# Sample attention of a hybrid decoder step: scores of two key groups in alternation, all groups turned first, w_uv as the moving side

## The chip, the cores and the metric

The kernel runs on all 8 cores of one Trainium2 chip. Each core holds the whole trunk for its own part of the prompt's 512 tokens and for one of the 8 sample requests; the cores exchange nothing. The metric is the device time in microseconds (us) of the slowest core. A run is compared by its time; the profile is of one execution, and it shows the span of each core from its first to its last instruction.

## The reference, cut to what matters

Layer 0 of two is multi-head latent attention (MLA), with 16 heads, a latent of 256 values and a rotary part of 32. For the one new token of a request, the sample attention goes over 4096 cached keys:

```
q_lat  = einsum("bthn,chn->bthc", q_nope, w_uk)
s_past = einsum("bthc,bkc->bhtk", q_lat, ckv_past) + einsum("bthr,bkr->bhtk", q_pe, kpe_past)
p      = softmax(concat([s_past, s_new]) * scale)
o_lat  = einsum("bhtk,bkc->bthc", p[past], ckv_past) + einsum("bhtk,bkc->bthc", p[new], c_kv)
o      = einsum("bthc,chv->bthv", o_lat, w_uv).reshape(B, T, 16 * 64)
return o @ w_o
```

The cached keys lie in pages that a table names. The prompt's own MLA attention stands before this in the kernel, `o @ w_o` for prompt and sample together behind it, and then the first MLP, the dilated attention of layer 1 and its MLP.

## The kernel before, in words

Every engine has one program written out by hand in its order, and engines meet at semaphores only. TensorE (PE) does the matmuls, VectorE (DVE) and ScalarE (ACT) the work on their results, GpSimd (POOL) the page gathers and the low halves of split weights, and SyncE's queue (SP) issues the other transfers.

The 4096 keys of a request are gathered by POOL in four groups of 1024 (`gather`), a row of 8 keys to a partition. A group is `gat[:, n, :]`: 2304 values to a partition, 8 times 256 latent values and 8 times 32 rotary ones. Two groups are a unit, so there are two units.

- `turn_group(n)` on DVE transposes group n in 32x32 blocks into `KT[n]` (L1508). Group 1 is turned when the prompt's last values are done (`output_ready`), and groups 0 and 2 beside them; group 3 comes after `row_max(0)`.
- `gather_scores(n)` on PE (L807 to L817) multiplies nine slices of 256 columns with the queries `qbd` (128x64 stationary each). Group n writes 64 partitions of the unit's bank: the even group of a unit the lower half, the odd one the upper half. All nine slices of one group come ahead of the next group's. A matmul on f32 stands as two records in the trace.
- `row_max(u)` (L1557, L1558) takes the maximum of each row of a unit on DVE, `spread_max(u)` (L821) brings the maxima of the rows of one head together through PE, `over_rows(u)` (L1563) reduces them, and `unit_exp(u)` on ACT (L2074) makes the exponentials.
- `turn_probs(u)` (L1567) turns them back on DVE, and `place_probs(u)` on ACT (L2083) copies four pieces of 64x128 into a cleared tile `pfin[u]`, in which each key slice has its own 32 columns.
- `unit_values(u)` on PE (L831) multiplies them with the latents, 16 matmuls of 256 columns in four column groups of 32. DVE and PE then combine the units by their maxima (L851, `low`, `wts`, `pick`), L861 adds the two units' latents, and DVE makes `olat` (L1595): 16 heads of 256 values.
- L870 to L876 multiply `olat` with `w_uv`: for each of 8 tiles of 128 outputs, `w_uv` is the stationary side and the 16 heads' `olat` the moving side, 16 columns wide. Of the 16 columns of a tile the two that belong to its heads are kept (L1602), into `oS`. ACT and POOL split `oS` into high and low parts, and `linear(KC, 2, MC, h_out, QUERIES)` starts, the output projection (L491, L492, L495).

`keep_busy(n)` puts n matmuls of 128 columns into an unused bank; nothing reads their results. SP issues the load of `w_uv` (L1254) when `unit_values(0)` has used `gat[:, 0]` (`group_summed`), whose room it takes, and behind it the last chunk of `w_omla` and the first of the MLP's weights (L1198). On DVE the order around the change is:

```python
row_max(0)
turn_group(3)
dve.wait_ge(tile_low, splits[0])
over_rows(0)
for i in range(2):
    dve.memset(pfin[i], 0.0)
turn_probs(0)
row_max(1)
over_rows(1)
turn_probs(1)
```

and ACT does `unit_exp(0)`, `place_probs(0)`, `unit_exp(1)`, `place_probs(1)`. Behind L2206 on POOL stand the low parts of the first two `w_omla` chunks in this stretch, 128x2048 each.

## Time and profile before

| | us |
|---|---|
| three runs | 762.85, 789.91, 761.5 |
| median | 762.85 |
| the profiled execution's own time | 765.2 |
| span of its slowest core (core 2) | 763.4 |
| spans of its cores | 747.8 to 763.4 |
| busy on core 2: PE | 709.6 (93%) |
| DVE | 455.6 (60%) |
| ACT | 320.4 (42%) |
| POOL | 223.8 (29%) |

The busy share is an average over all stages. The sample attention is a short stretch, from about 213 to 245 us on core 2; ahead of it lie the projections and the prompt's attention, behind it everything else. Core 2 is the slowest core and the one whose lines are read here, unless another is named. The granted clock of PE is given as a share of its full speed.

### The profile page before, as it was taken

To read this page: it belongs to the slowest core of one execution; us is meant where nothing else is said; L and a number is where in the kernel's file an instruction comes from. 1 tells how busy PE (TensorE), PEld (TensorE's weight loads), DVE (VectorE), ACT (ScalarE), POOL (GpSimd) and SP (SyncE) were. 2 spreads that over 40 slices of the span, in tenths; PEclk is the share of its full clock that TensorE was granted. 3 is DMA by queue.
4 is the path that set the end of the run, shared out by engine and by line. 5 is a ranking of instruction groups with operands and counts; after the bars stand their busy time and mean duration, and the time that the engine had idled before them with its cause. 6 is when DMAs were issued, how large, how long until landed. Compare 5 with 4: busy or idle time off the path is not lost.

```text
span 763.4 us, 11347 instructions; the slowest of 8 cores (747.8 to 763.4 us)
## 1 busy us (share of the span) xinstructions
PE 709.6 (93%) x4681; PEld 633.0 (83%) x4681; DVE 455.6 (60%) x669; ACT 320.4 (42%) x520; POOL 223.8 (29%) x123
## 2 busy tenths in 40 slices
PE   3699999999799989999999999997898988999996
PEld 3697777676468989999999999997898976878885
DVE  3758666564361587762336764543545756689984
ACT  6234356454431634342324334231222316697751
POOL 1524323122250169754226754020224200000000
PEclk9599999998599999999999999999999999999999
DMA  8501212051604158999676444309644539899940
GB/s 234 163 23 38 60 30 60 30 173 56 193 1 166 57 193 246 248 247 247 190 244 215 141 155 164 111 32 291 222 154 179 164 143 317 285 328 336 338 184 28
DMA packets 22677, 127.61 MB, mean 167 GB/s; under 512 B 3710, under 2 KB 4871, under 8 KB 10002
## 3 DMA queue, kind: packets, MB, share of 16 engines
q1 hardware_dynamic: 21858, 122.17, 50.7%
q0 software_dynamic: 768, 4.72, 1.9%
q8 instruction: 37, 0.61, 0.3%
q14 instruction: 14, 0.11, 0.1%
HBM read 123.12 MB, written 14.75 MB: 181 GB/s over the span
## 4 chain that ended last, share of the span: by engine, by line
PE 79%; DVE 7%; DMA 5%; ACT 4%; issue 2%; another core or an unknown queue 1%; POOL 1%; SPq 1%; DVEq 0%; ACTq 0%
PE ps L491 15%; PE ps L495 15%; PE ps L492 15%; PE ps L721 4%; PE ps L1140 4%; DMA wraw<-in_w_qkv 4%; PE ps L1104 3%; PE ps L503 2%; PE ps L735 2%; PE ps L767 2%; PE ps L1145 2%; PE ps L1108 2%; DMA wraw<-in_w_dkv 1%; PE ps L815 1%
## 5 line engine op out<-in xcount | busy, mean ns | idle before, releaser
L2206 POOL TENSOR_TENSOR whl<-wraw,whl 128x2048 fp32r<-128x2048 f32 (+5 forms) x56 | 116.5, 2103 | 205.9 <-ACT whl L1869 189.9
L1869 ACT ACTIVATE whl<-wraw 128x2048 fp32r<-128x2048 f32 (+3 forms) x69 | 75.3, 1133 | 106.1 <-PE ps L495 51.5
L491 PE MATMUL ps<-hA,whl 128*128 128x260 f32 (+2 forms) x352 | 104.9, 300 | 7.7 <-POOL whl L2206 4.5
L492 PE MATMUL ps<-hA,whl 128*128 128x260 f32 (+2 forms) x352 | 103.7, 297 | 0.0
L495 PE MATMUL ps<-hA,whl 128*128 128x260 f32 (+2 forms) x352 | 101.0, 297 | 0.0
L491 PEld LDWEIGHTS ps<-hA,whl 128*128 128x128 f32 x352 | 68.2, 194 | 8.4 <-POOL whl L2206 4.9
L492 PEld LDWEIGHTS ps<-hA,whl 128*128 128x128 f32 x352 | 68.1, 193 | 0.0
L495 PEld LDWEIGHTS ps<-hA,whl 128*128 128x128 f32 x352 | 66.4, 193 | 0.0
L2206 POOL TENSOR_TENSOR whlB<-wraw,whlB 128x2048 fp32r<-128x2048 f32 x9 | 42.4, 4716 | 43.8 <-ACT whlB L1869 43.8
L1361 DVE TENSOR_TENSOR tmp<-tmp 128x324 f32<-128x324 f32 x32 | 49.4, 1545 | 1.1
L2206 POOL TENSOR_TENSOR uT<-tmp,uT 128x324 fp32r<-128x324 f32 x32 | 40.4, 1278 | 26.3 <-ACT uT L1885 26.3
L1885 ACT ACTIVATE uT<-tmp 128x324 fp32r<-128x324 f32 x32 | 15.1, 474 | 73.3 <-DVE tmp L1361 73.3
L1609 DVE TENSOR_TENSOR whl<-wraw,whl 128x2048 fp32r<-128x2048 f32 x15 | 34.4, 2291 | 16.8 <-ACT whl L1869 16.8
L1365 DVE TENSOR_TENSOR ps<-ps,inverse 128x324 f32<-128x324 f32 x16 | 8.0, 503 | 54.8 <-PE ps L495 54.8
L491 PE MATMUL ps<-uT,whlB 128*128 128x324 f32 x128 | 39.8, 311 | 0.0
L495 PE MATMUL ps<-uT,whlB 128*128 128x324 f32 x128 | 39.8, 311 | 0.0
L491 PE MATMUL ps<-uT,whl 128*128 128x324 f32 x128 | 39.8, 311 | 0.0
L495 PE MATMUL ps<-uT,whl 128*128 128x324 f32 x128 | 39.8, 311 | 0.0
L492 PE MATMUL ps<-uT,whl 128*128 128x324 f32 x128 | 39.8, 311 | 0.0
L492 PE MATMUL ps<-uT,whlB 128*128 128x324 f32 x128 | 39.8, 311 | 0.0
L1869 ACT ACTIVATE whlB<-wraw 128x2048 fp32r<-128x2048 f32 x16 | 30.4, 1908 | 20.7 <-PE ps L495 20.7
L721 PE MATMUL ps<-kh_rows,qh 96*64 96x256 f32 (+2 forms) x96 | 38.5, 526 | 0.4 <-issue 0.3
(368 smaller groups left out, 1793.6 us busy)
## 6 DMA issues: line engine op xcount, KB each, us to landing
wraw<-in_w_up SPq DMA_DIRECT2D x20, 1024.0 KB, 7.3
wraw<-in_w_down SPq DMA_DIRECT2D x20, 1024.0 KB, 7.8
wraw<-in_w_qkv SPq DMA_DIRECT2D x18, 1024.0 KB, 6.8
out_ds<-in_state SPq DMA_DIRECT2D x18, 512.0 KB, 9.2
tail_w<-in_w_up SPq DMA_DIRECT2D x6, 1024.0 KB, 9.3
tail_h<-in_w_up SPq DMA_DIRECT2D x6, 1024.0 KB, 12.2
tail_h<-in_w_down SPq DMA_DIRECT2D x6, 1024.0 KB, 9.7
tail_w<-in_w_down SPq DMA_DIRECT2D x6, 1024.0 KB, 8.2
```

Of the source, the lines that this page charges most:

```text
L491: pe.matmul(ps[:, 2 * u + a, 0:w], hi(k), rhs(k, 0)[:, c], start=first, stop=False)
L492: pe.matmul(ps[:, 2 * u + a, 0:w], hi(k), rhs(k, 1)[:, c], start=False, stop=False)
L495: ins = pe.matmul(ps[:, 2 * u + a, 0:w], lo(k), rhs(k, 0)[:, c], start=False, stop=last)
L503: ins = pe.matmul(ps[:, 2 * u, 0:TS], w(k), rhs(k), start=start and n == 0, stop=stop and n == len(ks) - 1)
L721: ins = pe.matmul(ps[0:nq, 2 * (n % 2) + a, 0:(t + 1) * P], qh[:, h % 4, q0:q0 + nq], kh[:, h % 4, 0:(t + 1) * P], start=True, stop=True)
L735: ins = pe.transpose(ps[:, bank, b * P:(b + 1) * P], pr[:, n % 3, a, b * P:(b + 1) * P], ident[:])
L1104: pe.matmul(out, h1[:, f, hl, :], hi[:, k * 512:(k + 1) * 512], start=(f == hl == 0), stop=False)
L1140: pe.matmul(ps[:, 2 * a, :], uH[:, j % 2, 2 * part_ + k, hl, :], w[0][:, k, a * 512:(a + 1) * 512], start=(first and k == hl == 0), stop=F ...
L1361: return dve.tensor_tensor(out, out, out, ALU.mult)
L1609: ins = dve.tensor_tensor(dst(1), src, dst(0).bitcast(F32), ALU.subtract)
L1869: ins = act.activation(dst(0), src, ACT.Copy)
L2206: return pool.tensor_tensor(dst, src, hi.bitcast(F32), ALU.subtract)
```

## The change

The scores of a unit's two groups are written by one function, `unit_scores(u)`, which alternates between the groups, slice by slice, and so between the lower and the upper 64 columns of the array. It waits for both groups of its unit to be turned. DVE turns group 3 before `row_max(0)`; both `row_max` now stand ahead of both `over_rows`, the clearing of `pfin` between them. Half of `place_probs` moves from ACT to DVE, and ACT makes both exponentials first. For `w_uv`, `olat` (padded to 32 columns) becomes the stationary side and `w_uv` the moving one: eight matmuls of 256 columns in four column groups of 32. Their result has each head against all outputs of its column group, so DVE multiplies it with a mask `blocks`, a new table from the host, and a second small step on PE sums over rows to bring the outputs to their partitions; one copy then makes `oS`. The load of `w_uv` goes to the room of the turned group 0 (`KT_room[:, 2]`) and waits for `group_scored` 1 in place of `group_summed` 1; the `blocks` table is loaded ahead of it. The counts of `keep_busy` change.

```diff
@@ -135,10 +135,10 @@
         qS = sb("qS", [96, H, 1], F32, cm)
...
         oS = sb("oS", [P, DT, 1], F32, cm)
-        olat = sb("olat", [P, 2, H, 1], F32, cm)
+        olat = sb("olat", [P, 2, 32], F32, cm)
         qbd = sb("qbd", [P, 9, 2, 32], F32, cm)
         row_mask = sb("row_mask", [P, P // H], F32, cm)
-        unit_max = sb("unit_max", [P, 1], F32, cm)
+        unit_max = sb("unit_max", [P, 2], F32, cm)
         max_rows = sb("max_rows", [P, 2, P // H], F32, cm)
@@ -164,7 +164,9 @@
         kh_rows = sb("kh_rows", [P, 4 * NP], F32, cx)
...
         cx.close()
-        gat = sb("gat", [P, 9824], F32, cm)[:, 0:NG * GW].rearrange("p (n c) -> p n c", n=NG)
+        gat_room = sb("gat_room", [P, 9824], F32, cm)
+        gat = gat_room[:, 0:NG * GW].rearrange("p (n c) -> p n c", n=NG)
+        blocks = gat_room[:, NG * GW:NG * GW + 2 * P + 4]
         cx = ExitStack()
@@ -235,7 +237,7 @@
         xq = xT[:, :, REST:]
...
         wuk_pair = lambda p: sq[0:NOPE, p % 2, 0:2 * KVL].rearrange("p (a c) -> p a c", a=2)
-        wuv = gat[:, 0, 0:2 * H * VD].rearrange("p (k m) -> p k m", k=2)
+        wuv = KT_room[:, 2, 0:2 * H * VD].rearrange("p (k m) -> p k m", k=2)
         qrep = sq[:].rearrange("p a n -> p (a n)")[:, 0:8 * H].rearrange("p (j h) -> p j h", j=8)
@@ -246,6 +248,7 @@
         pexp = [flat[:, i * UC:(i + 1) * UC] for i in range(2)]
...
         pfin = [flat[:, (4 + 2 * i) * UC:(6 + 2 * i) * UC] for i in range(2)]
+        head_blocks = pexp[0]
         token_squares = [den[:, t:t + 1] for t in range(NB_T)] + [den[0:SC, NB_T:NB_T + 1]]
@@ -254,6 +257,12 @@
         squared = [rstd[:], sq[:, 1, :]]
         halves = lambda x: x.rearrange("p (a b) -> p a b", a=2)
+        def placed(u, g, q):
+
+            dst = pfin[u][64 * q:64 * q + 64, :].rearrange("p (g s h) -> p g s h", g=2, s=KPP)[:, g, :, 0:H]
+            src = pturn[u][64 * g:64 * g + 64, :].rearrange("p (s h) -> p s h", s=KPP)[:, :, H * q:H * (q + 1)]
+            return dst, src
+
         def turned(a, b0, n, c):
@@ -804,16 +813,16 @@
             pe.wait_ge(tile_taken, tiles[0])
-            def gather_scores(n):
-                u, g = n // 2, n % 2
-                if n == 0:
+            def unit_scores(u):
+                if u == 0:
                     pe.wait_ge(queries_spread, 2)
-                pe.wait_ge(keys_turned, n + 1)
-                kt = KT[n][:, 0:KPP * KVL].rearrange("p (s j q) -> p s j q", s=KPP, j=8)
+                pe.wait_ge(keys_turned, 2 * u + 2)
                 for j in range(9):
-                    moving = kt[:, :, j, :] if j < 8 else KT[n][:, KPP * KVL:]
-                    ins = pe.matmul(ps[64 * g:64 * g + 64, u, 0:UC], qbd[:, j, :, :].rearrange("p q h -> p (q h)"), moving,
-                                    start=(j == 0), stop=(j == 8), skip_group_check=True)
+                    for g in range(2):
+                        kt = KT[2 * u + g]
+                        moving = kt[:, 0:KPP * KVL].rearrange("p (s j q) -> p s j q", s=KPP, j=8)[:, :, j, :] if j < 8 else kt[:, KPP * KVL:]
+                        ins = pe.matmul(ps[64 * g:64 * g + 64, u, 0:UC], qbd[:, j, :, :].rearrange("p q h -> p (q h)"), moving,
+                                        start=(j == 0), stop=(j == 8), skip_group_check=True)
                 ins.then_inc(group_scored, 1)
@@ -823,6 +832,7 @@
             def unit_values(u):
                 pe.wait_ge(probs_placed, u + 1)
+                pe.wait_ge(second_placed, u + 1)
                 if u == 0:
@@ -834,18 +844,15 @@
                     if c % KPP == KPP - 1:
                         ins.then_inc(group_summed, 1)
-            gather_scores(0)
-            gather_scores(1)
-            gather_scores(2)
+            unit_scores(0)
+            keep_busy(5)
+            unit_scores(1)
+            keep_busy(2)
             spread_max(0)
-            keep_busy(3)
-            gather_scores(3)
-            keep_busy(3)
             spread_max(1)
-            keep_busy(1)
+            keep_busy(4)
             unit_values(0)
-            keep_busy(4)
             pe.wait_ge(rows_ready, 1)
@@ -853,7 +860,7 @@
             ins.then_inc(key_den_ready, 1)
             unit_values(1)
-            keep_busy(4)
+            keep_busy(3)
             pe.wait_ge(weights_ready, 1)
@@ -867,12 +874,17 @@
             pe.wait_ge(latent_taken, 1)
             u = z_begin()
-            for f in range(DT):
-                if f % 2:
-                    keep_busy(1, 5)
-                for k in range(2):
-                    ins = pe.matmul(ps[:, 2 * u, f * H:(f + 1) * H], wuv[:, k, f * P:(f + 1) * P],
-                                    olat[:, k, :, 0], start=(k == 0), stop=(k == 1), skip_group_check=True)
+            for k in range(2):
+                for g in range(4):
+                    ins = pe.matmul(ps[32 * g:32 * g + 32, 2 * u, 0:2 * P], olat[:, k, :], wuv[:, k, g * 2 * P:(g + 1) * 2 * P],
+                                    start=(k == 0), stop=(k == 1), skip_group_check=True)
+            z_end(ins)
+            keep_busy(2, 5)
+            pe.wait_ge(blocks_taken, 1)
+            u = z_begin()
+            for a in range(2):
+                ins = pe.matmul(ps[:, 2 * u, 4 * a:4 * a + 4], head_blocks[:, a * P:(a + 1) * P], blocks[:, 2 * P:],
+                                start=True, stop=True, skip_group_check=True)
             z_end(ins)
@@ -1250,8 +1262,10 @@
                     load_wuk(j)
...
                 chunk("w_omla", c)
-            sp.wait_ge(group_summed, 1)
-            sp.dma_start(gat[:, 0, 0:2 * H * VD], io["w_uv"][0]).then_inc(wuv_in, 16)
+            sp.wait_ge(scores_ready, NI)
+            sp.dma_start(blocks, io["blocks"]).then_inc(blocks_in, 16)
+            sp.wait_ge(group_scored, 1)
+            sp.dma_start(KT_room[:, 2, 0:2 * H * VD], io["w_uv"][0]).then_inc(wuv_in, 16)
             chunk("w_omla", 3)
@@ -1553,9 +1567,9 @@
             turn_group(2)
             def row_max(u):
-                dve.wait_ge(group_scored, 2 * u + 2)
-                link(dve.tensor_reduce(unit_max[:], ps[:, u, 0:UC], AX, ALU.max))
-                dve.tensor_scalar(max_rows[:, u, :], row_mask[:], unit_max[:, 0:1], -MLA_SCALE, ALU.mult,
+                dve.wait_ge(group_scored, u + 1)
+                link(dve.tensor_reduce(unit_max[:, u:u + 1], ps[:, u, 0:UC], AX, ALU.max))
+                dve.tensor_scalar(max_rows[:, u, :], row_mask[:], unit_max[:, u:u + 1], -MLA_SCALE, ALU.mult,
                                   ALU.mult).then_inc(unit_max_ready, 1)
@@ -1566,17 +1580,28 @@
                 dve.wait_ge(keys_exp, u + 1)
                 dve.transpose(pturn[u], pexp[u]).then_inc(probs_turned, 1)
+            turn_group(3)
             row_max(0)
-            turn_group(3)
             dve.wait_ge(tile_low, splits[0])
-            over_rows(0)
             for i in range(2):
                 dve.memset(pfin[i], 0.0)
+            dve.memset(olat[:], 0.0)
+            row_max(1)
+
+            def place_probs(u):
+
+                dve.wait_ge(probs_turned, u + 1)
+                for q in range(2):
+                    ins = dve.tensor_copy(*placed(u, 1, q))
+                ins.then_inc(second_placed, 1)
+
+            over_rows(0)
+            over_rows(1)
             turn_probs(0)
-            row_max(1)
-            over_rows(1)
+            place_probs(0)
             turn_probs(1)
+            place_probs(1)
             dve.scalar_tensor_tensor(out=low[:], in0=nb3[:, 0:1], scalar=nb3[:, 1:2], in1=nb3[:, 2:3],
@@ -1592,15 +1617,16 @@
             dve.wait_ge(latent_ready, 1)
...
             for k in range(2):
-                ins = dve.scalar_tensor_tensor(out=olat[:, k, :, 0], in0=pnb[:], scalar=ckvT[:, k, NP:NP + 1],
+                ins = dve.scalar_tensor_tensor(out=olat[:, k, 0:H], in0=pnb[:], scalar=ckvT[:, k, NP:NP + 1],
                                                in1=ps[:, 7, k * H:(k + 1) * H], op0=ALU.mult, op1=ALU.add)
...
             u = z_take()
+            dve.wait_ge(blocks_in, 16)
+            free_link(dve.tensor_tensor(head_blocks, ps[:, 2 * u, 0:2 * P], blocks[:, 0:2 * P], ALU.mult))
+            dve.sem_inc(blocks_taken, 1)
+            u = z_take()
             splits[0] += 1
-            for a in range(2):
-                r = slice(a * VD, (a + 1) * VD)
-                ins = dve.tensor_copy(oS[r, :, 0], ps[r, 2 * u, a:DT * H:H + 2])
-            free(ins)
+            free(dve.tensor_copy(oS[:, :, 0].rearrange("p (g a) -> p a g", a=2), ps[:, 2 * u, 0:8].rearrange("p (a g) -> p a g", a=2)))
             def chunk_lo(c):
@@ -2076,16 +2102,14 @@
             def place_probs(u):
                 act.wait_ge(probs_turned, u + 1)
-                for g in range(2):
-                    for q in range(2):
-                        dst = pfin[u][64 * q:64 * q + 64, :].rearrange("p (g s h) -> p g s h", g=2, s=KPP)[:, g, :, 0:H]
-                        src = pturn[u][64 * g:64 * g + 64, :].rearrange("p (s h) -> p s h", s=KPP)[:, :, H * q:H * (q + 1)]
-                        ins = act.activation(dst, src, ACT.Copy)
+                for q in range(2):
+                    ins = act.activation(*placed(u, 0, q), ACT.Copy)
                 ins.then_inc(probs_placed, 1)
-            for u in range(2):
-                unit_exp(u)
-                place_probs(u)
+            unit_exp(0)
+            unit_exp(1)
+            place_probs(0)
+            place_probs(1)
             act.wait_ge(low_ready, 1)
@@ -2348,11 +2372,14 @@
     i = np.arange(P)
...
     sd = np.concatenate([-(d * (P - i))[:, None] * slopes[None, :] / DIL_SCALE for _, d in GROUPS], 1)
+    column = np.arange(2 * P)
+    blocks = np.concatenate([(i[:, None] % 32 < H) & (i[:, None] % 32 == i[:, None] // 32 * 4 + column[None, :] // VD),
+                             i[:, None] // 32 == np.arange(4)[None, :]], 1)
     halves = np.zeros((P, 2, P), np.float32)
...
         "ident": np.eye(P, dtype=np.float32), "ones": np.ones((P, P), np.float32), "sdist": sd.astype(np.float32),
-        "half": halves.reshape(P, 2 * P),
+        "blocks": blocks.astype(np.float32), "half": halves.reshape(P, 2 * P),
         "heads": (i[:, None] % H == i[None, :] % H).astype(np.float32),
```

## Rows read from the trace of the kernel before

**Rows 1.** Spans and mean granted clock of two cores

```profile
core 0: 760.0 us, clock 0.959
...
core 2: 763.4 us, clock 0.963
```

**Rows 2.** Chain that ended last, core 2: start us, us, engine and line

```profile
213.23 6.97 PE ps L815 x39
...
222.44 2.49 DVE KT_room L1508
...
224.98 4.10 PE ps L815 x18
...
230.57 1.86 PE ps L831 x32
...
232.44 1.09 PE ps L478 x8
...
233.52 0.49 PE ps L851 x4
...
236.96 0.80 PE ps L861 x8
...
238.96 0.42 PE ps L874 x4
...
243.57 1.89 PE ps L478 x8
...
245.46 0.27 PE ps L491
```

**Rows 3.** Timeline of DVE, core 2: start us, us, engine, line, operation, form

```profile
212.40 2.58 DVE L1508 STREAM_TRANSPOSE KT_room<-gat 128x2304 f32<-128x2304 f32 x1 [1.56 <-PE ps L767]
...
215.54 2.58 DVE L1508 STREAM_TRANSPOSE KT_room<-gat 128x2304 f32<-128x2304 f32 x1
...
229.11 0.42 DVE L1557 TENSOR_REDUCE unit_max<-ps 128x1 f32<-128x256 f32 x1 [2.75 <-PE ps L815]
...
231.09 0.45 DVE L1567 STREAM_TRANSPOSE tmp<-tmp 128x256 f32<-128x256 f32 x1 [0.63 <-ACT tmp L2074]
...
234.98 0.22 DVE L1591 TENSOR_SCALAR dnew<-heads,wr 16x16 f32<-16x16 f32 x1
```

**Rows 4.** Instructions of line 1558, core 2: ns min/median/max, first and last start

```profile
L1558 DVE TENSOR_SCALAR max_rows<-row_mask,unit_max x2: 230/997/1764, 220.7 to 229.6; 128x8 f32<-128x8 f32 x2
```

**Rows 5.** Timeline of POOL, core 2

```profile
217.89 9.02 POOL L2206 TENSOR_TENSOR whl<-wraw,whl 128x2048 fp32r<-128x2048 f32 x2 [0.92 <-ACT whl L1869]
...
244.28 0.24 POOL L2206 TENSOR_TENSOR hA<-oS,hA 128x32 fp32r<-128x32 f32 x1 [17.38 <-ACT hA L1885]
```

**Rows 6.** The chain earlier, core 2: one pair of the prompt's values

```profile
179.07 1.88 PE ps L767 x16
```

**Rows 7.** Stretches of line 815 alone, core 2: PE busy (records), PEld, clock, DMA

```profile
215.50:216.00 0.50, 0.50 (x4) 0.34 (x3) 1.00 0.00 0
...
216.50:217.00 0.50, 0.50 (x8) 0.33 (x3) 1.00 0.00 0
```

**Rows 8.** Timeline of ACT, core 2

```profile
230.49 0.48 ACT L2074 ACTIVATE tmp<-ps,nb 128x256 f32<-128x256 f32 x1 [2.82 <-DVE nb L1563]
...
231.57 1.27 ACT L2083 ACTIVATE tmp<-tmp 64x128 f32<-64x128 f32 x4 [0.51 <-DVE tmp L1567]
```

**Rows 9.** Timeline of PE, core 0

```profile
209.97 10.21 PE L815 MATMUL ps<-KT_room,qbd 128*64 128x256 f32 x54
...
236.62 1.65 PE L478 MATMUL ps<-ident,ones 128*128 128x128 f32 x6 [1.62 <-DMA gat<-in_w_uv]
...
248.17 0.62 PE L491 MATMUL ps<-hA,whl 128*128 128x324 f32 x1
```

**Rows 10.** Stretches, core 2, then core 0: PE, PEld, DVE, ACT, POOL busy, PEclk

```profile
242.00:247.00 5.00, 5.00 (x29) 5.00 (x29) 0.33 (x2) 0.23 (x1) 0.24 (x1) 0.66 0.02 7
...
236.00:248.00 12.00, 11.38 (x53) 11.38 (x54) 0.33 (x2) 0.23 (x1) 0.24 (x1) 0.51 0.31 129
```

More of the change, by code:

```diff
@@ L280, in program @@
          norm_low, inverse_ready, root_ready, pages_ready, scores_ready, max_ready, probs_ready, turned_ready, turned_taken,
-         output_ready, reciprocal_ready, output_taken, queries_kept, query_latents, queries_cleared, wuv_in, query_copied,
+         output_ready, reciprocal_ready, output_taken, queries_kept, query_latents, queries_cleared, wuv_in, blocks_in, blocks_taken, second_placed, query_copied,
          new_products, queries_spread, keys_turned, group_scored, unit_max_ready, max_spread, bias_ready, keys_exp,
@@ L293, in program @@
              "pages_ready", "scores_ready", "max_ready", "probs_ready", "turned_ready", "turned_taken", "output_ready",
-             "reciprocal_ready", "output_taken", "queries_kept", "query_latents", "queries_cleared", "wuv_in",
+             "reciprocal_ready", "output_taken", "queries_kept", "query_latents", "queries_cleared", "wuv_in", "blocks_in", "blocks_taken", "second_placed",
              "query_copied", "new_products", "queries_spread", "keys_turned", "group_scored", "unit_max_ready", "max_spread",
```

## The prediction

> **What bounds the kernel now.** First the spans of the cores: core 2 is the slowest with 763.4 us, core 0 follows with 760.0 [rows 1]. The profiled execution took 765.2 us, so 1.8 lie around the span; the median of the runs is 762.85, 2.35 below this execution. I make the sum on core 2's span and carry the difference over to the median. Then the chain that ended last, cut to the sample attention [rows 2]. It lies on PE almost all the way: scores of three groups, a detour over DVE, scores of group 3, values, fillers, the `w_uv` product, and at 245.46 the first matmul of the projection. Behind this point the engines wait for PE or for loads that are paced by PE's progress, so what this stretch loses or gains should pass to the end one for one. Last the other engines' timelines beside it: DVE turns groups back to back from 212.40 on [rows 3], ACT is short [rows 8], POOL splits weights [rows 5].
>
> **Scores.** A group alone takes 4.10 for 18 records [rows 2], 228 ns each. Two halves of the array are seen together in two places. The prompt's values use the same 128x64 form in alternating halves: 16 records in 1.88 [rows 6], and by the code their mean width is 256 columns, so 118 ns each. And where one group follows the other in the other half, eight records lie in half a microsecond instead of four [rows 7]. I take 36 records of 118 ns = 4.2 for a unit. Bounds: 2.1 at the 58 ns of four column groups (32 records in 1.86 [rows 2]), 8.2 if nothing overlaps; the same form decides for 4.2.
>
> `unit_scores(0)` starts when group 1 is turned, 212.40 + 2.58 = 214.98 [rows 3], 1.8 later than the scores started before, and ends at 219.2. Groups 2 and 3 now follow each other on DVE from 215.54: 220.7. `keep_busy(5)` is ten records at 0.136 (eight in 1.09 [rows 2]), 1.4, and hides in that wait. `unit_scores(1)`: 220.7 to 224.9. Before, the last group ended at 224.98 + 4.10 = 229.08, since DVE turned it only after `row_max(0)`.
>
> **Maximum.** `row_max(1)`: reduction 0.42 [rows 3], to 225.4. The scaling behind it took 230 ns once and 1764 once [rows 4]; the long one began at 220.7 and the next work of DVE at 222.44 [rows 2], when the first of POOL's two splits ended (217.89 + 9.02/2 = 222.40 [rows 5]). So it waits out a POOL split, and in the new order it meets the second, which ends at 226.91. `row_max(0)`, moved behind `turn_group(3)`, meets the first one; it has until 224.9, as have the clearings of `pfin` and `olat`. I take 226.95, against 229.80 before (229.11 + 0.42 + 0.23 and a hand-over): 2.85 earlier. Bounds: 1.3 better without the wait, and one whole split of 4.5 worse if POOL went first again. What is queued behind this wait on DVE is `over_rows(0)`, so unit 0's exponentials no longer run ahead of unit 1's scores.
>
> **Exponentials and placing.** `over_rows(0)` is free at 227.1; an exponential needs 0.6 from its start to DVE's next step (230.49 to 231.09 [rows 3, 8]). Unit 0's ends at 227.75 and unit 1's, ACT's next, at 228.35. DVE turns unit 0 back in 0.45 [rows 3]; ACT's two copies start behind its second exponential, 2 x 0.32 (four in 1.27 [rows 8]): 229.0. DVE's two copies of the same form run beside them; at ACT's duration they end at 228.85, and it takes 0.5 each before they are late. `unit_values(0)` starts at 229.05 instead of 230.57: only 1.5 earlier, as the placing, once done under the scores, now stands open.
>
> **Values to `olat`.** Values 1.86, L851 0.49 without the 1.09 of fillers ahead of it [rows 2], values 1.86: 233.3. `rows_ready` (DVE's second turn and copies, ACT's `wts`) comes near 230.6 and hides under the first values, with 0.3 to spare; the weights need 1.2 from L851's end to 234.98 + 0.22 [rows 3] and hide under the second. `keep_busy(3)`, 0.8, and from L861 to the start of the `w_uv` product 2.0 as before (236.96 to 238.96 [rows 2]): 236.1, 2.85 earlier.
>
> **`w_uv`.** Before: 238.96 to 243.57, then fillers of 1.89, in all 6.5. After: 16 records at 58 ns, 0.95; DVE's mask product over 256 columns from PSUM, 0.42 as the reduction of that size, with hand-overs 0.5; two small matmuls, 0.5 as L851; `keep_busy(4)` 1.1, which covers the copy, ACT's and POOL's split (0.95 from 243.57 to 244.28 + 0.24 [rows 2, 5]). In all 3.1, projection at 239.2. Bounds: 2.7 more if the column groups run one by one.
>
> **Loads.** On core 2 `w_uv` came in time though it was asked for only in the first values, some 7 us ahead; core 0 waited 1.62 for it [rows 9]. Now it has 17 us: no cost, and this wait goes. `blocks` is an eighth of its size (260 of 2048 columns), asked for when the prompt's last scores are done, ahead of 212, and needed at 237; no load stands behind it on SP but `w_uv`. It shares the DMA engines with POOL's last gathers, which are wanted only from 215.5 on [rows 3]. The last `w_omla` chunk and the MLP's first come at most 12 us earlier and still wait for POOL's splits at 222.4 and 226.9; their readers stand behind the projection's start.
>
> **Sum.** 245.46 - 239.2 = 6.25. Core 2's clock was 0.66 between 242 and 247 [rows 10], two thirds of that at 1.2 GHz, after matmuls of 16 columns; the projection's first matmuls still took 0.27 [rows 2]. If the clock stays at 2.4 GHz, some 0.5 of the projection is saved too. 6.75 in all: span 756.65, execution 758.45, on the median's scale **756**. The 2% that tell a change from none are 15 us.
>
> **The rivals.** *The halves don't overlap.* For: the two halves stream different keys, and nobody here alternated them for nine slices. Against: rows 6 and 7. Price: 8.2 a unit, so scores end at 214.98 + 8.2 + 1.4 + 8.2 = 232.8, the maximum at 233.45, and the 12.25 from there (226.95 to 239.2) give 245.7: 0.25 lost, 0.5 gained by the clock, **762.6**. The Trainium skill, "TensorE: Matmul & The Clock Gate", section "The mechanism", says weight loads run beside matmuls in flight only where the row group differs, and both halves here use all rows. By that rule this rival would be the forecast; the values' 58 ns a record over all rows speaks against it.
>
> *The clock falls in the new pause (slower).* Before, PE went from the prompt's values straight into the scores; now it waits 1.8 for the turning of group 1. If the clock goes to 1.2 GHz there and stays through both units, a unit takes 8.4 and the fillers 2.7: scores end at 234.5, the maximum at 235.15 instead of 226.95, +8.2 against 6.75, **764.3**. It decides from 13.5 us of matmul time at the lower level; core 0 had 12 us of it (0.51 from 236 to 248 [rows 10]), after 1.62 of waiting and narrow matmuls. For: such waits ahead of a fall. Against: wide matmuls stand on both sides of the pause. The section "HAM oscillation — how this bites in real kernels" of the same page of the Trainium skill tells of such falls where PE's short work alternates with waits, and by it this rival would gain weight.
>
> *More than forecast.* Core 0 needed 38.2 from its first scores to the projection [rows 9], core 2 only 32.2. Where such a core is the slowest, its low stretch and its wait go as well: 38.2 - (1.9 + 24.2) = 12 us, **751**.
>
> *Something late comes at the low level after all,* or the copies and hand-overs are longer: 759 to 761.
>
> **Chances.** Forecast 0.60 (its own range 753 to 759), more 0.15, late losses 0.08, no overlap 0.09, clock 0.08. The range 750 to 762 holds the forecast, most of the second and the third; the last two and the lower tail stay out, about 0.2. No case reaches 2% on either side: faster 0.03, within 0.95, slower 0.02.
>
> **What would show it.** Right: scores of a unit at about 4.2 in the trace; L1508's last two back to back; the scaling of `row_max(1)` ending with POOL's second split; projection start 24 us after group 1 is turned; `w_uv`'s product below 1 us; clock 1.00 to the projection. Wrong: a unit at 8; a clock near 0.5 from the pause on; `unit_values` held by DVE's copies; or a gain here that a later load takes back.

## The result, and the profile after

The changed kernel took **754.68 us** in the median (753.6 to 756.48, five runs), the kernel before 762.85. The ratio is 0.9906 with a 95% interval of 0.9884 to 0.9927, so 5.6 to 8.8 us are gained: within 2%, as forecast, and well apart from nothing. The profiled execution took 753.6 us. In later batches many executions, those of the kernel before too, lost clock in stretches that no edit touches; the ratios leave these out, and most verdicts below go by the stretch on eight cores, which repeats to 0.05 us where its clock holds.

I read the same stretch on every core: from the end of group 1's turning on DVE to the first matmul of the output projection, in starts of PE's timeline. By it core 2 of before had 30.13 (212.40 + 2.58 [rows 3] to 245.11; the piece of the chain [rows 2] begins 0.35 later). Beside it stands the time from there to the first matmul of line 512 (503 in the kernel before), layer 1's product of the own token with `w_qkv`: if the gain were given back behind the projection, it would be longer.

| kernel | stretch on the 8 cores | projection to line 512 |
|---|---|---|
| before | 29.43 to 36.26 | 261.16 to 262.89 |
| after | 24.24 to 24.25 on six, 24.46 on cores 2 and 3 | 261.12 to 261.18 |

Spans and mean granted clock of two cores of after, the second its slowest:

```profile
core 0: 740.7 us, clock 0.977
...
core 3: 751.8 us, clock 0.966
```

PE's timeline on core 0 of after: start us, us, line, operation, form, records; in brackets the idle time before and what ended it.

```profile
199.69 3.68 PE L776 MATMUL ps<-wt,v 128*64 128x320 f32 x16 [0.87 <-issue]
203.29 1.24 PE L763 MATMUL ps<-ident,rdens 64*64 64x64 f32 x12
206.13 4.11 PE L824 MATMUL ps<-KT_room,qbd 128*64 128x256 f32 x36 [1.59 <-DVE KT_room L1522]
...
211.63 4.11 PE L824 MATMUL ps<-KT_room,qbd 128*64 128x256 f32 x36
...
218.01 0.39 PE L830 MATMUL ps<-max_rows,heads 128*128 128x8 f32 x2 [1.51 <-DVE max_rows L1572]
...
219.81 1.93 PE L841 MATMUL ps<-gat_room,tmp 128*32 128x256 f32 x32 [0.42 <-ACT tmp L2106]
...
227.11 1.07 PE L879 MATMUL ps<-KT_room,olat 128*32 128x256 f32 x16
...
230.23 0.42 PE L500 MATMUL ps<-hA,whl 128*128 128x324 f32 x1
```

A unit of 36 records now takes what one group of 18 took [rows 2], 4.11 against 4.10. The old `w_uv` product of 4.6 [rows 2] is 1.07. The projection's first matmul takes 0.42 here against 0.62 on this core before [rows 9]. The wait of 1.51 ahead of the second L830 is the prediction's wait for POOL's second split. DVE and POOL on core 0 of after show why:

```profile
206.53 5.04 DVE L1522 STREAM_TRANSPOSE KT_room<-gat_room 128x2304 f32<-128x2304 f32 x2
...
211.92 1.57 DVE L1572 TENSOR_SCALAR max_rows<-row_mask,unit_max 128x8 f32<-128x8 f32 x1
...
216.24 1.71 DVE L1572 TENSOR_SCALAR max_rows<-row_mask,unit_max 128x8 f32<-128x8 f32 x1
...
219.13 0.46 DVE L1596 COPY tmp<-tmp 64x128 f32<-64x128 f32 x2
...
228.25 0.42 DVE L1625 TENSOR_TENSOR tmp<-ps,gat_room 128x256 f32<-128x256 f32 x1 [1.31 <-PE ps L879]
```

```profile
208.89 9.04 POOL L2230 TENSOR_TENSOR whl<-wraw,whl 128x2048 fp32r<-128x2048 f32 x2 [0.93 <-ACT whl L1895]
```

The first fence's L1522 x2 are groups 2 and 3 back to back. Both scalings of 128x8 take over 1.5 us where the form alone takes 0.23 [rows 4], and the second ends at 217.95, POOL's second split at 217.93.

Cores 2 and 3 differ in one place. PE's timeline on core 3 of after:

```profile
206.01 1.95 PE L776 MATMUL ps<-wt,v 128*64 128x320 f32 x16 [0.87 <-issue]
207.89 0.92 PE L763 MATMUL ps<-ident,rdens 64*64 64x64 f32 x12
210.78 5.79 PE L824 MATMUL ps<-KT_room,qbd 128*64 128x256 f32 x36 [1.97 <-DVE KT_room L1522]
```

Stretches of core 3 of after (busy time of PE, PEld, DVE, ACT, POOL; granted clock; DMA share and GB/s):

```profile
211.00:213.00 2.00, 2.00 (x16) 1.50 (x14) 1.97 (x2) 1.81 (x2) 0.87 (x1) 0.74 0.02 4
213.00:215.00 2.00, 2.00 (x12) 1.41 (x10) 2.00 (x2) 2.00 (x2) 1.46 (x1) 0.50 0.00 0
215.00:217.00 2.00, 2.00 (x17) 1.35 (x15) 1.62 (x2) 0.26 (x1) 2.00 (x1) 0.91 0.00 0
```

And line 1572 on core 3 of after, ns min/median/max:

```profile
L1572 DVE TENSOR_SCALAR max_rows<-row_mask,unit_max x2: 231/640/1049, 217.1 to 222.4; 128x8 f32<-128x8 f32 x2
```

Behind the new pause the granted clock is 0.50, that is 1.2 GHz, and it is back by the end of unit 0, which takes 5.79. Unit 1 then ends 1.5 later than on core 0; POOL's second split ends at 222.58 on this core (213.54 + 9.04), and the second scaling, begun at 222.4, takes 0.23. So the loss of 1.68 stands in place of the wait of 1.5, and only 0.21 arrives at the projection (24.46 against 24.25).

### The profile page after: what moved, and what is told of

The parts are those of the page before. It is cut to its first block, busy times and chain, and to the rows that moved or that the text cites. A ratio compares the mean times of both kernels' runs of the same rounds, so it can differ in the third digit from the quotient of the medians.

```text
span 751.8 us, 11316 instructions; the slowest of 8 cores (740.7 to 751.8 us)
## 1 busy us (share of the span) xinstructions
PE 698.8 (93%) x4663; PEld 624.1 (83%) x4663; DVE 453.7 (60%) x674; ACT 318.9 (42%) x516; POOL 223.8 (30%) x123
## 4 chain that ended last, share of the span: by engine, by line
PE 79%; DVE 7%; DMA 6%; ACT 4%; issue 2%; POOL 1%; SPq 0%; DVEq 0%; ACTq 0%
PE ps L500 15%; PE ps L504 14%; PE ps L501 14%; PE ps L730 5%; PE ps L1152 4%; DMA wraw<-in_w_qkv 4%; PE ps L1116 3%; PE ps L512 2%; PE ps L776 2%; PE ps L744 2%; PE ps L1157 2%; PE ps L1120 2%; DMA wraw<-in_w_dkv 1%; PE ps L824 1%; POOL whl L2230 1%
## 5 line engine op out<-in xcount | busy, mean ns | idle before, releaser
L500 PEld LDWEIGHTS ps<-hA,whl 128*128 128x128 f32 x352 | 67.3, 191 | 6.8 <-issue 3.4
L501 PEld LDWEIGHTS ps<-hA,whl 128*128 128x128 f32 x352 | 67.2, 191 | 0.0
L504 PEld LDWEIGHTS ps<-hA,whl 128*128 128x128 f32 x352 | 65.5, 190 | 0.0
```

The lines of the kernel that those rows point to most:

```text
L500: pe.matmul(ps[:, 2 * u + a, 0:w], hi(k), rhs(k, 0)[:, c], start=first, stop=False)
L501: pe.matmul(ps[:, 2 * u + a, 0:w], hi(k), rhs(k, 1)[:, c], start=False, stop=False)
L504: ins = pe.matmul(ps[:, 2 * u + a, 0:w], lo(k), rhs(k, 0)[:, c], start=False, stop=last)
```

## The experiments

Two theories stood against each other on the gain. **Mine**: it has two parts of similar size, scores in half the time and a wide `w_uv` product that also keeps the clock up; what remains is POOL's lock on the scaling. **Rivals**: the early load of `w_uv` is what gains; the alternation is not needed, only the new order; the fillers or the pause decide.

**Scores alone** (`e1_scores_only`): the changed kernel with the old `w_uv` product.

```diff
-            for k in range(2):
-                for g in range(4):
-                    ins = pe.matmul(ps[32 * g:32 * g + 32, 2 * u, 0:2 * P], olat[:, k, :], wuv[:, k, g * 2 * P:(g + 1) * 2 * P],
-                                    start=(k == 0), stop=(k == 1), skip_group_check=True)
...
+            for f in range(DT):
+                if f % 2:
+                    keep_busy(1, 5)
+                for k in range(2):
+                    ins = pe.matmul(ps[:, 2 * u, f * H:(f + 1) * H], wuv[:, k, f * P:(f + 1) * P],
+                                    olat[:, k, :, 0], start=(k == 0), stop=(k == 1), skip_group_check=True)
```

> Scores, maxima, placing and loads as in the changed kernel, the w_uv product as before (16 columns moving). The stretch is measured from the end of group 1's turning to the projection's first matmul; the changed kernel has 24.25 to 24.46 us on its eight cores, the kernel before 29.4 to 36.3. Theory (the two parts add up, and the clock fell because of the narrow w_uv matmuls): olat ready 21.3 us after the turning as in the changed kernel, then 5.6 as on core 5 before, so 26.9 where the clock holds, and on most cores a clock near 0.5 in the last 5 to 10 us and 28 to 32; time 757 to 760. Rival (the clock fell because of the scores' and values' order or their waits): clock 1.00 to the projection on all cores and 26.9 everywhere, time 757.

Median 780.14 (764.48 to 836.3), too scattered to set against the kernel before by time. The stretch was 28.77, 28.92, 28.60, 26.86, 30.10, 28.57, 28.82 and 26.87 on the eight cores. It is 26.9 on cores 3 and 7, where the clock fell in the new pause only and was 1.00 through the `w_uv` product, and 1.7 to 3.2 more on the six where it fell in the product; on three of these six (cores 0, 1 and 6) it had also fallen ahead of the values, which made the product start 1.1 later (22.13 behind the turning against 21.03 on core 4). Projection to line 512 grew to as much as 262.87 on the six. PE's timeline on core 4 of this kernel:

```profile
228.78 0.59 PE L881 MATMUL ps<-olat,KT_room 128*128 128x16 f32 x4
...
229.53 1.23 PE L881 MATMUL ps<-olat,KT_room 128*128 128x16 f32 x8
...
231.17 1.73 PE L881 MATMUL ps<-olat,KT_room 128*128 128x16 f32 x8
```

The same eight records take 0.96 on core 2 ahead of the fall. There is no wait in the product, as core 0's row shows: PE is busy for all of its 6.80 us, and the clock, at 1.00 up to 233.1, comes to 0.79 over the row all the same.

```profile
229.20:236.00 6.80, 6.80 (x51) 6.80 (x50) 0.33 (x2) 0.23 (x1) 0.24 (x1) 0.79 0.01 2
```

So the clock falls in the narrow matmuls, without idleness there. On seven of the eight cores of before the first matmul of the projection took 0.62 as well, the lower clock's size, against 0.42 on core 5 (cores 2 and 0 stand in rows 9 and 10).

**`w_uv` alone** (`e2_wuv_only`): the kernel before with the new product, its table and its early load.

```diff
-            sp.wait_ge(group_summed, 1)
-            sp.dma_start(gat[:, 0, 0:2 * H * VD], io["w_uv"][0]).then_inc(wuv_in, 16)
+            sp.wait_ge(scores_ready, NI)
+            sp.dma_start(blocks, io["blocks"]).then_inc(blocks_in, 16)
+            sp.wait_ge(group_scored, 1)
+            sp.dma_start(KT_room[:, 2, 0:2 * H * VD], io["w_uv"][0]).then_inc(wuv_in, 16)
...
```

> Scores, maxima and placing as before, the w_uv product, its mask step and its load as in the changed kernel. Theory: 23.8 from group 1's turning to the w_uv product as before, then 3.1 as in the changed kernel: 26.9 on all cores, clock 1.00 up to the projection; time 757. So each part is worth 2.5 at the full clock, and this one also the clock's 0.5 to 6. Rival (the clock falls by itself late in this stretch): some cores at 28 or more with a clock below 0.8 there, time 759 or more.

Median 766.6 beside 769.07 for the kernel before; ratio 0.9979 (0.9923 to 1.0036), so not parted from no change by time: stretch and following part together fell by 5.7 in the mean of the cores (293.9 to 288.2), which lies at the edge of that interval. The stretch was 27.01 to 27.02 on six cores, 27.21 and 27.32 on the two whose clock was low at its start; 1.00 to the projection on all, and 261.15 to 261.18 behind it. The two parts now stand apart. On a core whose clock held before (core 5, 29.43), the product is worth 2.42, to 27.01, and the scores 2.76, to 24.25; on the others the kept clock comes on top, 0.7 to 6.8 in the stretch (the most on core 0, with its wait for the load) and up to 1.7 behind it.

**One group after the other** (`e3_one_after_other`): same order of everything, but no alternation.

```diff
-                for j in range(9):
-                    for g in range(2):
+                for g in range(2):
+                    for j in range(9):
```

> The changed kernel with the two groups of a unit one after the other instead of slice by slice. Theory (halves overlap only if they alternate): a unit takes 7.0 to 8.2 instead of 4.1; two units cost 5.8 to 8.2 more, less the 1.5 that row_max(1) no longer waits for POOL: stretch 28.5 to 31. Rival (PE runs two halves beside each other in whatever order they stand): a unit 4.1, stretch 24.3.

One run of 762.11. On core 0 of this kernel:

```profile
208.64 7.15 PE L824 MATMUL ps<-KT_room,qbd 128*64 128x256 f32 x36 [1.62 <-DVE KT_room L1522]
```

The same 36 records take 7.15 instead of 4.11, and the stretch 28.89 on two cores and 30.57 to 31.79 on six, where unit 0 ran in part at the lower clock (8.84, 10.05). Halves that alternate run side by side. The Trainium skill, "TensorE: Matmul & The Clock Gate", section "The mechanism", lets a weight load run beside matmuls in flight only where the row group differs; here both halves use all rows and differ in columns alone, and the measurement decides: 4.11. Even within one group, all rows and one half, weight loads took 0.34 of half a microsecond that PE's matmuls filled [rows 7].

**Scaling on ACT** (`e4_scale_on_act`): the two instructions that wait for POOL leave DVE.

```diff
-                dve.tensor_scalar(max_rows[:, u, :], row_mask[:], unit_max[:, u:u + 1], -MLA_SCALE, ALU.mult,
-                                  ALU.mult).then_inc(unit_max_ready, 1)
...
+                dve.tensor_scalar(row_mask[:], row_mask[:], -MLA_SCALE, None, ALU.mult)
...
+                act.activation(max_rows[:, u, :], row_mask[:], ACT.Copy, scale=unit_max[:, u:u + 1]).then_inc(unit_max_ready, 1)
```

> The changed kernel with the scaling behind row_max on ACT (an activation with a per-partition scale) instead of DVE's tensor_scalar; the constant factor is put into row_mask beforehand. Theory (the scaling waits out POOL's weight split): no step of 1 us or more there, PE's wait of 1.5 ahead of the second spread_max goes, stretch 23.0 on the cores that had 24.25. Rival (the wait is something else, as the hand-over from PSUM): 24.2 to 24.4.

752.62 and 762.54. The stretch was 22.93 on five cores, 1.32 less than after, so the wait was POOL's. ACT's scaling takes 0.30, and PE's two L830 run together:

```profile
220.60 0.77 PE L830 MATMUL ps<-max_rows,heads 128*128 128x8 f32 x4
...
222.89 1.93 PE L841 MATMUL ps<-gat_room,tmp 128*32 128x256 f32 x32 [0.52 <-ACT tmp L2109]
```

The Trainium skill, "SBUF — State Buffer", section "Who interferes with whom", says that DVE's `tensor_scalar` can need the port pair that it shares with POOL and that only one of them holds at a time, and that ACT waits for neither; rows and runs agree (1.71 on DVE, 0.30 on ACT). On cores 4, 5 and 7, where the clock fell in the pause, the stretch was 24.46: once the wait is gone, nothing takes up that loss any more.

**The pause filled** (`e5_pause_filled`).

```diff
+            pe.wait_ge(queries_spread, 2)
+            keep_busy(10)
             unit_scores(0)
```

> The changed kernel with ten filler matmuls (0.14 us each, 1.4 us) put into TensorE's pause of 1.6 to 2.0 us ahead of unit 0, after the queries are spread. Theory (the pause itself lets the clock fall on cores 2 and 3 of the changed kernel, where unit 0 took 5.79 us instead of 4.11): unit 0 takes 4.11 us on all eight cores, and the stretch from the end of group 1's turning to the projection is 24.24 us on all eight. Rival (the clock falls there for another reason, for instance what came before the pause): units of 5.8 us or more on some cores all the same, and the stretch is 24.46 there. Either way the stretch hardly moves, as the wait for the second unit's scaling takes up the loss; the time is that of the changed kernel within 2 us.

One run of 764.87. Unit 0 took 4.11 on all eight cores, and the stretch stayed at 24.24 to 24.28 on seven. My size for the fillers was wrong by two: a filler is two records, ten take 2.50 and not 1.4, so they overran the pause; unit 0 started at 0.6 to 1.6 us behind the turning instead of 0.15, which the wait for POOL took up. Core 3 had 25.93, from a second fall that I had not named: behind the wait for the scaling.

```profile
220.60 0.39 PE L830 MATMUL ps<-max_rows,heads 128*128 128x8 f32 x2 [1.22 <-DVE max_rows L1574]
...
222.41 3.62 PE L841 MATMUL ps<-gat_room,tmp 128*32 128x256 f32 x32 [0.42 <-ACT tmp L2108]
```

The values take 3.62 instead of 1.93, and the granted clock from 222.5 to 224 on this core is 0.50.

**No fillers** (`e6_no_fillers`): every `keep_busy` between unit 0 and the projection left out.

```diff
             unit_scores(0)
-            keep_busy(5)
             unit_scores(1)
-            keep_busy(2)
             spread_max(0)
             spread_max(1)
-            keep_busy(4)
             unit_values(0)
...
```

> The changed kernel without any filler matmul between unit 0's scores and the projection (the waits of the stretch, of 1.5 to 7 us, then leave TensorE idle). Theory (the fillers hold the clock at 2.4 GHz): the granted clock falls to half in the stretch on most cores, unit 1, the values, the w_uv product and the first matmuls of the projection go at up to twice their time, and the stretch is 25.5 to 28 us, with up to 2 us more lost in the projection. Rival (they are not needed here, and delay the matmuls behind them): clock 1.00 all along and a stretch of 23.5 to 24.3 us.

One run of 774.01. The stretch was 24.55 on core 4 and 28.38 to 30.29 on the others, and the projection began at half clock on all eight. PE's timeline on core 5 of this kernel:

```profile
221.22 0.59 PE L830 MATMUL ps<-max_rows,heads 128*128 128x8 f32 x2 [1.93 <-DVE max_rows L1565]
223.18 3.64 PE L841 MATMUL ps<-gat_room,tmp 128*32 128x256 f32 x32 [1.37 <-ACT tmp L2099]
...
238.12 0.64 PE L500 MATMUL ps<-hA,whl 128*128 128x324 f32 x1 [0.84 <-POOL hA L2223]
```

On cores 3, 5, 6 and 7, whose unit 0 took 4.11, the fillers are worth 4.7 to 6.0 us, more than the 1.3 to 3.8 that I had put on them. On cores 0 to 2 the clock had also fallen in the pause ahead of unit 0 (5.79 to 7.08), which no filler of the changed kernel covers; on core 4 they are worth 0.3.

**The load of `w_uv` late** (`e7_load_late`).

```diff
-            sp.wait_ge(group_scored, 1)
+            sp.wait_ge(group_summed, 1)
```

> The changed kernel with the load of w_uv asked for where the kernel before asks for it (when a group's values are summed, about 15 us after group 1's turning), not after unit 0's scores (about 5 us after it). Theory (the early load is a part of the gain): its halves are asked for at about turn + 15 and are 6 to 8 us under way beside the other loads, so the w_uv product starts at turn + 22 to 24 instead of 21.13, with TensorE waiting for the load ahead of it, and the stretch is 25 to 27.5 us. Rival (the load is quick enough from either place): the stretch stays at 24.24 us.

One run of 767.6. Both sides were half right. On cores 2 and 5 the stretch stayed at 24.25: on core 2 the load was asked for at 225.55 and PE did not wait for it at 230.85. On four others PE waited, as on core 4, where it was asked for at 220.69 and came at 227.76, after 7.1 us:

```profile
227.76 1.59 PE L487 MATMUL ps<-ident,ones 128*128 128x128 f32 x6 [1.70 <-DMA KT_room<-in_w_uv]
229.28 1.94 PE L879 MATMUL ps<-KT_room,olat 128*32 128x256 f32 x16
```

The wait also costs the clock (1.94 for 1.07), and the stretch is 26.86 to 28.95 there. (Of the other two, 24.46 and 25.35, the clock alone is the cause.) So the early load is worth 0 to 3.3 by core (core 4's 27.55 against 24.25; core 1's 28.95 has the fall behind the pause in it too), and the wait on core 0 before [rows 9] was of this kind.

**Unit 0 ahead** (`e8_unit0_ahead`): in the variant with ACT's scaling, `spread_max(0)` stands between the halves of unit 1's scores, and unit 0 is turned and placed before `row_max(1)`; the four fillers ahead of the values go.

```diff
-            unit_scores(1)
+            unit_scores(1, lambda: spread_max(0))
...
+            over_rows(0)
+            for i in range(2):
+                dve.memset(pfin[i], 0.0)
+            dve.memset(olat[:], 0.0)
+            turn_probs(0)
+            place_probs(0)
+            row_max(1)
+            over_rows(1)
+            weigh_units()
+            turn_probs(1)
+            place_probs(1)
```

> The variant with the maxima scaled on ScalarE, and in it unit 0 taken all the way first: its maximum is spread between the halves of unit 1's scores, and its exponentials are turned and placed before unit 1's maximum is taken, so that its values start while unit 1 is still in its softmax. Theory (after the scaling no longer waits for GpSimd, the path is the softmax of both units one after the other on VectorE and ScalarE, some 5 us of it unit 0's): values of unit 0 start 2 to 4 us earlier than at turn + 12.5, and the stretch is 20.5 to 22.3 us where the clock holds. Rival (the second unit's own chain, maximum to values, is the path, and unit 0's work only delays it on the same engines): stretch 22.9 to 24 us.

One run of 763.77; stretch 24.07 to 24.09 on six cores, 24.83 and 24.84 on two, whose unit 0 took 7.0: a miss, worse than without the new order (22.93). DVE's timeline on core 0 of this kernel has the reason, and POOL's under it:

```profile
215.52 2.58 DVE L1596 COPY tmp<-tmp 64x128 f32<-64x128 f32 x2
218.14 0.42 DVE L1572 TENSOR_REDUCE unit_max<-ps 128x1 f32<-128x256 f32 x1
```

```profile
208.75 9.04 POOL L2239 TENSOR_TENSOR whl<-wraw,whl 128x2048 fp32r<-128x2048 f32 x2 [0.92 <-ACT whl L1898]
```

DVE's two copies, 0.46 elsewhere, now met POOL's second split, which ends at 217.79, and `row_max(1)` stood behind them.

**Both pauses closed** (`e9_scale_filled`): ACT's scaling and ten fillers ahead of unit 0. **Unit 0 ahead, placed by ACT** (`e10_ahead_on_act`): also the order of the last kernel, with all four copies of unit 0 on ACT and the clearing ahead of them. **The changed kernel again** (`after_again`) beside them. The diff is of the second against the last kernel.

```diff
+            pe.wait_ge(queries_spread, 2)
+            keep_busy(10)
             unit_scores(0)
...
-            over_rows(0)
             for i in range(2):
                 dve.memset(pfin[i], 0.0)
-            dve.memset(olat[:], 0.0)
+            dve.memset(olat[:], 0.0).then_inc(values_cleared, 1)
+            over_rows(0)
             turn_probs(0)
-            place_probs(0)
...
-                for q in range(2):
-                    ins = act.activation(*placed(u, 0, q), ACT.Copy)
+                for a, q in [(0, 0), (0, 1), (1, 0), (1, 1)][:4 - 2 * u]:
+                    ins = act.activation(*placed(u, a, q), ACT.Copy)
```

> The changed kernel with both pauses of TensorE in the stretch closed: the maxima are scaled on ScalarE, so that the second unit's no longer waits for GpSimd, and ten fillers stand in the pause ahead of unit 0, so that the clock holds. Theory (the two edits add up): unit 0 takes 4.11 us and the stretch is 22.93 us on all eight cores, against 24.25 to 24.46 in the changed kernel; the time is 1 to 2 us under that of the changed kernel run beside it. Rival (the earlier projection only waits for its weights): the stretch is 22.93 but the part behind it is longer by as much, and the time is that of the changed kernel.

> Unit 0 taken ahead again, now with what held it up removed: its placing is all on ScalarE (in the earlier variant VectorE's two copies of it took 2.58 us beside GpSimd's weight split), the buffers are cleared before its maximum is spread, and the pause ahead of unit 0 is filled. Theory (the second unit's own chain, maximum to values, then is the path and starts at the end of its scores): its values start at turn + 13.4 to 13.9 instead of 14.4 in the variant with the scaling alone on ScalarE, and the stretch is 21.9 to 22.5 us; the time 1.5 to 2.5 us under the changed kernel's. Rival (another shared step comes late, as in the variant before): stretch 22.9 us or more.

> The changed kernel itself once more, beside the two variants on the same chip. Stretch 24.2 to 24.5 us on cores whose clock holds outside the new pause; ratio to the kernel before 0.985 to 0.995, as measured first.

| kernel | ratio to before | stretch |
|---|---|---|
| e9_scale_filled | 0.991 (0.9848 to 0.9973) | 23.16 to 24.11 |
| e10_ahead_on_act | 0.9867 (0.9761 to 0.9972) | 22.33 to 22.91 |
| after_again | 0.9906 (0.9837 to 0.9976) | 24.24 to 25.92 |

No unit 0 of the two variants took more than 4.11, but ten fillers held it up by 0.4 to 1.3, and in the first much of the gain went there: its 22.93 on all eight cores was missed, while the second reached its 21.9 to 22.5 on three. By time neither is parted from the changed kernel. In the changed kernel itself the clock fell on seven of the eight cores somewhere: behind the pause on five, ahead of the values on two. Projection to line 512 is 261.13 to 261.19 in all three, so nothing is given back.

**Five fillers** (`e11_five_fillers`): the second variant with fewer fillers ahead of unit 0.

```diff
-            keep_busy(10)
+            keep_busy(5)
             unit_scores(0)
```

> The variant with unit 0 ahead and its placing on ScalarE, with five fillers ahead of unit 0 instead of ten: ten took 2.50 us, more than the pause of 1.6 to 2.0 us, and pushed unit 0 to turn + 0.6 to 1.2 us. Theory (five take 1.25 us, fit into the pause and are enough to hold the clock): unit 0 starts at turn + 0.15 with 4.11 us on all cores, and the stretch is 21.9 us. Rival (a rest of the pause of 0.3 to 0.8 us still lets the clock fall): unit 0 of 5.4 us or more on some cores, stretch 22.5 to 24 there. The time is 1 to 3 us under the changed kernel's, with an interval that may not part the two.

Ratio 0.9824 (0.9698 to 0.995); 752.28 the profiled run. The stretch is 22.04 to 22.21 on all eight cores, near the theory's 21.9; on three of them unit 0 started at 0.26 to 0.47 behind the turning, not at 0.15. PE's timeline on core 0 of this kernel:

```profile
206.60 1.38 PE L487 MATMUL ps<-ident,ones 128*128 128x128 f32 x10
208.21 4.11 PE L826 MATMUL ps<-KT_room,qbd 128*64 128x256 f32 x36 [0.23 <-DVE KT_room L1525]
...
219.15 0.39 PE L832 MATMUL ps<-max_rows,heads 128*128 128x8 f32 x2 [0.22 <-ACT max_rows L2104]
219.47 1.93 PE L843 MATMUL ps<-gat_room,tmp 128*32 128x256 f32 x32
```

No wait in it is over 0.3 us up to the values. The stretch is 2.2 shorter than the changed kernel's, of which 1.3 are the scaling on ACT (22.93) and the rest unit 0 taken ahead, and the point estimate is the lowest, but the intervals overlap: by time, that it beats the changed kernel is not shown. Nor is it shown that five fillers hold the clock: where it fell in the changed kernel, the records of L763 ahead of the pause had taken 0.92, and here they took 1.19 to 1.53 on all eight cores. Ten fillers did hold it, on five cores with 0.92 to 0.94 (one in e5, two in e9, two in e10).

## Why the prediction was right, and where it was not

Times here are from the end of group 1's turning, so that cores compare.

- **Scores**: 4.2 forecast, 4.11 measured; unit 1 starts at 5.65 (5.7 forecast). The like form decided rightly, and the rival without overlap has its own kernel now: 28.89 to 31.79 in the stretch.
- **Maximum**: the second scaling ends at 11.97 by the forecast (226.95) and at 11.97 on core 0 (217.95). The values of unit 0 start at 13.83 (14.07 forecast). The difference lies in the exponentials: ACT's copies start at 13.15, not 13.37. The copies took 0.63 for the 0.64 forecast and ended last; DVE's, 0.23 each, were done before.
- **`w_uv`**: product at 21.13 (21.1 forecast). Here two small misses cancel, which is luck: the values started 0.24 early, and from there to the product it took 7.30, not 7.05. From there to the projection 3.12 (3.1), the projection at 24.25 (24.2). PE waited for the load on no core.
- **Behind the projection**: 0.5 was forecast for the kept clock; core 2 had 261.73 before and 261.16 after, 0.57. No transfer took anything back.
- **The clock, missed in part.** "1.00 to the projection" failed on cores 2 and 3, and the rival "the clock falls in the new pause" took place there. Its price was wrong in the length of the fall, which ended within unit 0 (+1.68, not 4.2 for each unit and the fillers doubled). That the wait for POOL takes up part of such a loss did stand in its sum (scores 9.6 later, the maximum 8.2); with so short a fall it took up all but 0.21.
- **The sum, somewhat small.** The forecast was made on core 2, the slowest of the profiled execution, and 6.75. On core 2 against after's slowest core, stretch and following part give 30.13 + 261.73 - 24.46 - 261.17 = 6.23. Of the half us less, 0.21 is the fall in the pause, and 0.35 comes from the start of the sum, 245.46 being the chain's piece and 245.11 the matmul. The medians moved by 8.17, the ratio says 7.2 (5.6 to 8.8). Core 2 lost nearly the least of the eight to the clock before: the mean over the cores was 293.94 for the two parts together, and 285.45 after, a gain of 8.5, with 12.7 on core 0. The forecast's 756 is 1.3 too high. A share of what the rival "more than forecast" named would explain it, as the slowest core changes from run to run; this is not shown, since the interval holds both 6.23 and 8.5.
- The profiled spans differ by more, 763.4 - 751.8 = 11.6, of which 4.35 are an earlier end of the turning on the slowest core (214.98 on core 2 before, 210.63 on core 3 after; on the cores of either kernel it comes between 204 and 215) and not the change's, and 1.0 lies behind line 512.

## What to carry to other kernels

Price a row against its own stretch, then ask which losses overlap: here a clock loss of 1.7 hid behind a lock of 1.5. Filling the pause alone gained 0.2 at most (e5: 24.24 to 24.28 on seven cores), and taking away the lock alone gained 1.3 where the clock held and nothing where it fell (e4: 22.93 and 24.46). With both taken away by ten fillers the stretch was 23.16 to 24.11 (e9), as the fillers overran the pause: a filler is to be sized by its own row. Where DVE waited for POOL, another order only changed which instruction waited (e8); moving it to ACT removed the wait (e4, e10). When a clock loss is spread over cores, work the sum on several of them: here core 2 alone gives 6.2 and the mean of the eight 8.5.

## What the runs showed of the hardware

- The clock fell in a stretch in which PE was busy by its records for 6.80 of 6.80 us, while the moving side was 16 columns wide (e1); with the same product 256 columns wide it held on all eight cores (e2). The wide product is also shorter, 1.07 against 4.6; no run separates the two.
- What stood ahead of a pause of 1.3 to 2.0 us went with whether unit 0 lost clock. Eight kernels leave the pause ahead of unit 0 open (the changed kernel, its repeat, e1, e3, e4, e6, e7 and e8: 64 cores). On 20 cores the twelve small records of L763 took 0.92 to 0.97, the clock having been at 2.4 GHz through them or nearly so: unit 0 was slow on 19 (5.79, 8.84 in e3). On 32 they took 1.18 to 1.51, the clock rising just then, and unit 0 was undisturbed on all. On twelve they took 1.53, still at 1.2 GHz; unit 0 went on at that level for a while on nine (5.42 to 7.08, 10.05 in e3) and was undisturbed on three. The one exception among the 20 is core 2 of e7:

```profile
207.84 0.92 PE L763 MATMUL ps<-ident,rdens 64*64 64x64 f32 x12
210.73 4.11 PE L824 MATMUL ps<-KT_room,qbd 128*64 128x256 f32 x36 [1.98 <-DVE KT_room L1522]
```

  So a full clock ahead of the pause does not settle it. Why a clock that has just risen outlasts the pause is open; no run varied it.
- Where the pause was filled (e5, e9, e10, e11), unit 0 took 4.11 on all 32 cores; five of them had L763 at 0.92 to 0.94, all with ten fillers.
- While POOL's splits ran, DVE's scalings took 1.57 and 1.71 for 0.23, and its two copies 2.58 for 0.46 (e8). The reductions from PSUM (0.39 to 0.42) and the transposes ran beside POOL at their usual time.
